# Token pieces of 512, 512 and 8 columns instead of three of 344 in the input projection of a hybrid decoder step

### What does this kernel compute?

```python
mod = jax.nn.silu(c) @ P['w_ada'] + P['b_ada']
sh1, sc1, g1, sh2, sc2, g2 = jnp.split(mod[:, None, :], 6, axis=-1)
h = _rmsnorm(x, P['norm_pre_mix']) * (1.0 + sc1) + sh1
proj = h @ P['w_in']                     # (1032 x 1024) @ (1024 x 2560)
p_rwkv, q, k, v = jnp.split(proj, _offsets((RWKV_COLS,) + SWA_SIZES), axis=-1)
y_rwkv, wkv_T, shift_T = _rwkv7(p_rwkv, shift0, wkv0, P)
...                                      # rotary, sliding-window attention, w_out, residual
ff, conv_T = _conv_ffn(h2, conv0, P)
```

### What was edited?

The projection no longer calls `product`: the same loops stand in place, and the three pieces of the tokens are columns 0 to 512, 512 to 1024 and 1024 to 1032. They go to the same three banks. The copy out of PSUM becomes two instructions, one for the two full banks and one for the eight columns of the third. All else is as it was.

```diff
-                product(n % 2, spl[:, n % 2], XS[:], (lambda k: (h_lo, k + 1)) if n == 0 else None).then_inc(proj_ready, 1)
+                for k in range(KD):
+                    if n == 0:
+                        pe.wait_ge(h_lo, k + 1)
+                    for term, (a, b) in enumerate(((0, 0), (0, 1), (1, 0))):
+                        for t, (lo, up) in enumerate(((0, T // 2), (T // 2, T), (T, N))):
+                            mm = nc.tensor.matmul(ps[:, 3 * (n % 2) + t, 0:up - lo], spl[:, n % 2, a, k * P:(k + 1) * P],
+                                                  XS[:, k, b, lo:up], start=(k == 0 and term == 0),
+                                                  stop=(k == KD - 1 and term == 2))
+                mm.then_inc(proj_ready, 1)
...
-                nc.scalar.activation(slices(PT[:, ORDER[n], PO:PW]), three(n % 2), ACT.Copy).then_inc(proj_out, 1)
+                nc.scalar.activation(PT[:, ORDER[n], PO:PO + T].rearrange("p (s t) -> p s t", s=2), ps[:, 3 * (n % 2):3 * (n % 2) + 2],
+                                     ACT.Copy)
+                nc.scalar.activation(PT[:, ORDER[n], PO + T:PW], ps[:, 3 * (n % 2) + 2, 0:NS], ACT.Copy).then_inc(proj_out, 1)
```

### What did one profiled run look like?

One profiled execution on the slowest core, in us unless ns is written; L12 is line 12 of the kernel. 1 busy time (PEld: TensorE's weight loads), 2 busy tenths in 40 slices (PEclk: granted clock), 3 DMA queues, 4 the chain that ended last, 5 costly groups with the idle time before them and its releaser, 6 DMA issues.

```text
span 1531.7 us, 28084 instructions
## 1 busy us (share of the span) xinstructions
PE 1388.9 (91%) x12232; PEld 1288.7 (84%) x12232; DVE 913.7 (60%) x1201; ACT 592.9 (39%) x814; POOL 287.6 (19%) x292
## 2 busy tenths in 40 slices
PE   4799999776778987889987999999999999999996
PEld 1699999644567877479957999999999999999996
DVE  3743333467457777752479877778777766343455
ACT  3311221365455453422255444334444434333432
POOL 0000000000022201302434333333323310020123
PEclk7899999898789999899998999999999999999998
DMA  9332111334100002013221222222112227855361
GB/s 347 132 94 80 45 42 56 105 122 164 56 3 3 4 4 67 29 58 137 78 88 38 92 74 83 83 83 83 63 63 83 83 100 256 283 165 179 114 222 70
DMA packets 60345, 150.62 MB, mean 98 GB/s; under 512 B 7144, under 2 KB 29176, under 8 KB 59312
## 3 DMA queue, kind: packets, MB, share of 16 engines
q1 hardware_dynamic: 60224, 148.84, 28.1%
HBM read 124.19 MB, written 23.02 MB: 96 GB/s over the span
## 4 chain that ended last, share of the span: by engine, by line
PE 77%; DVE 12%; ACT 6%; issue 2%; DMA 2%; SPq 1%; DVEq 0%; ACTq 0%
PE ps L711 17%; PE ps L1222 17%; PE ps L1301 16%; PE ps L1232 10%; PE ps L816 4%; DMA raw<-ada 2%; PE ps L692 2%; PE ps L1156 2%; PE ps L1125 1%; ACT S L1393 1%; PE ps L773 1%; DVE Z L2576 1%; PE ps L1045 1%; PE ps L1177 1%; ACT PR L1403 1%
## 5 line engine op out<-in xcount | busy, mean ns | idle before, releaser
L711 PE MATMUL ps<-XS,spl 128*128 128x344 f32 x1872 | 297.0, 321 | 7.3 <-DVE XS L2106 7.3
L711 PEld LDWEIGHTS ps<-XS,spl 128*128 128x128 f32 x1872 | 296.0, 189 | 7.8 <-issue 7.1
L1301 PE MATMUL ps<-XS,OPS 128*128 128x344 f32 x1056 | 169.1, 320 | 0.0
L1301 PEld LDWEIGHTS ps<-XS,OPS 128*128 128x128 f32 x1056 | 166.7, 188 | 0.6 <-DVE XS L2636 0.2
L1222 PE MATMUL ps<-XT,OPS 128*128 128x344 f32 x960 | 160.5, 319 | 0.4 <-DVE OPS L2603 0.4
L1232 PE MATMUL ps<-XS,OPS 128*128 128x344 f32 x960 | 158.4, 320 | 0.0
L1232 PEld LDWEIGHTS ps<-XS,OPS 128*128 128x128 f32 x960 | 153.2, 188 | 0.0
L1222 PEld LDWEIGHTS ps<-XT,OPS 128*128 128x128 f32 x960 | 152.3, 188 | 0.7 <-DVE OPS L2603 0.7
L2099 DVE TENSOR_TENSOR spl<-raw,spl 128x1024 fp32r<-128x1024 f32 x26 | 31.8, 1225 | 154.5 <-ACT spl L1352 154.4
L1222 PE MATMUL ps<-XS,OPS 128*128 128x344 f32 x720 | 120.3, 320 | 0.0
L2576 DVE SCALAR_TENSOR_TENSOR Z<-U,par,Z 128x1023 f32<-128x1023 f32 x88 | 113.5, 1290 | 4.2 <-ACT Z L1765 1.7
(11 more groups left out here) (376 smaller groups left out, 2255.7 us busy)
## 6 DMA issues: line engine op xcount, KB each, us to landing
raw<-ada SPq DMA_DIRECT2D x48, 512.0 KB, 5.1
raw<-up SPq DMA_DIRECT2D x34, 512.0 KB, 4.5
g_dram<-Z SPq DMA_DIRECT2D x22, 516.0 KB, 6.0
WR<-down SPq DMA_DIRECT2D x22, 512.0 KB, 4.7
WR<-down SPq DMA_DIRECT2D x11, 1024.0 KB, 4.9
raw<-w_in SPq DMA_DIRECT2D x20, 512.0 KB, 3.4
XF<-g_dram SPq DMA_DIRECT2D x28, 344.0 KB, 5.7
GR<-g_dram SPq DMA_DIRECT2D x16, 344.0 KB, 4.7
```

What stands on the lines that cost most here:

```text
L711: mm = nc.tensor.matmul(ps[:, 3 * bank_set + t, 0:SL], w[:, a, k * P:(k + 1) * P], x[:, k, b, t * SL:(t + 1) * SL], start=(k == order[0] a ...
L1301: mm = nc.tensor.matmul(ps[:, BANKS[x], 0:SL], w, v, start=(p == 0 and f == 0 and term == 0), stop=(p == PAIRS - 1 and f == 1 and term == 2))
```

### How long did it take before?

| | before |
|---|---|
| time, median of 3 runs | 1525.74 us (1525.49 to 1530.08) |
| profiled execution, its own time | 1533.47 us |
| profiled execution, span | 1531.7 us, mean granted clock 0.954 |
| TensorE matmuls, busy | 1388.9 us (91%), 12232 instructions |
| TensorE weight loads, busy | 1288.7 us (84%), 12232 instructions |
| VectorE, busy | 913.7 us (60%) |
| ScalarE, busy | 592.9 us (39%) |
| L711 matmuls of 344 columns | 1872 records, 297.0 us busy |

### Faster or slower?

The kernel now needs 3.2% more time.

With the pieces of 512, 512 and 8 columns the kernel takes 1577.91 us (median of 4 runs, 1574.28 to 1579.88) against 1527.91 us before (median of 4, 1525.49 to 1531.4): ratio 1.032, 95% interval 1.0299 to 1.034. It is 50.0 us slower.

The account below looks back on a forecast made before the run. The prediction took TensorE to bound the projection: a group grows from 467 ns to 451 + 110 = 561 ns, 94 ns more, which over 480 groups makes 45 us. It forecast 1570 us, range 1542 to 1579.

Parts of the forecast that it names:

- What bounds the stage: Projection: TensorE bounds it and ScalarE waits for TensorE, so time added to a matmul group reaches the end in full.
- the exposed weight load: Projection, each group: 8 columns can't hide a 128x128 weight load, so the short piece costs 110 ns.
- two short products elsewhere in the program: 128x128 four-byte weights: matmuls of 9 columns take 111 ns each, of 128 columns at most 130 ns each.
- The term that was mis-sized: Projection, each group: two pieces of 512 take 2 x (213.3 + 12.3) = 451 ns, with 12.3 ns per instruction.
- The strongest way to the other side: Projection: the 8 columns hide wholly, a group shrinks to 451 ns, giving back 7.5 us: 1518 us; faster had chance 0.05.

### Why was the prediction right?

The prediction was 1570 us (1542 to 1579), slower; measured are 1577.91 us. The mechanism held, and one term of the sum was too small, so the measured time lies near the upper end of the range.

- **What bounds the stage.** The prediction held that TensorE bounds the projection, so that time added to a group of three matmuls goes into the end in full. The projection grew from 229 us (55.03 to 284.08 us) to 279.1 us, and the median time by 50.0 us. ScalarE waited for TensorE before and after; its second copy out cost nothing that can be seen. From 66 us to the end of the projection a group took 472 ns before (1386 matmuls in 217.94 us) and 577 ns after (1395 in 268.15 us), 105 ns more; over 480 groups that is 50.4 us, the whole loss.
- **Main cause: the exposed weight load.** The 50 us are lost because 8 columns can't hide the 0.11 us load of the weights for the next matmul: of the 577 ns of a group, the two wide pieces take 465 and the short one with this wait 112, where 110 were forecast. Each matmul loads its 128x128 weights while the matmul before it streams. The prediction took 110 ns for this load, from two short products elsewhere in the program that cost about the same with 9 and with 128 columns, and said that 8 columns can't hide it. With the change, the load that runs beside the 8 columns and the load after it start 0.11 us apart. With weights of 32 columns for the piece that follows the 8 columns, the projection was 34.6 us shorter (244.6 against 279.1 us); with the same cut to the 8-column piece's own weights it was 278.3 us, no shorter to speak of; with 128 columns in place of 8 it was 279.0 us. So the cost hangs on the load that runs beside the short piece, not on the short piece's columns, its number of instructions or its own weights. The Trainium skill, page "TensorE: Matmul & The Clock Gate", section "LDWEIGHTS (loading the stationary operand)", gives a load the time of its columns over 1.2 in nanoseconds; an estimate by it is 107 ns for 128 columns and 27 ns for 32. The traces agree: 0.11 and 0.03 us from a load to the next behind a short piece. The 0.03 us is no clean measure of the short load, because the short piece itself takes about as long; but the 79 ns that each group with a short load saved fit the difference of the two estimates, 80 ns.
- **The term that was mis-sized: the two wide pieces.** The prediction split the 155.6 ns of a piece of 344 columns into 143.3 ns of streaming and a fixed 12.3 ns for each instruction, which made 451 ns for two pieces of 512. With the short piece left out of 23 of 24 groups, a piece of 512 took 232 ns, a pair 465 ns. Two wide pieces therefore cost nearly what three of 344 do (0.453 against 0.456 ns a column): the extra time grows with the columns and isn't a fee for each instruction. So next to nothing was saved to set against the load, and the kernel without the short piece ran at 0.9985 (0.9965 to 1.0006) of the time before. The 14 ns by which a pair was too cheap make 7 us in 480 groups. A smaller error went the other way: the prediction's 467 ns for a group before came from 257 matmuls in 40 us, a count that takes in matmuls cut by the ends of the stretch; 472 ns were measured, which takes 2 us off. Together they are the 5 us by which the loss was too small, 45 us forecast and 50.0 us measured. Most of the other 3 us between 1570 and 1577.91 us is the time before, which was 1525.74 us when the prediction was made and 1527.91 us with one more run.
- **The strongest way to the other side** was that 8 columns, whose weights are already in place, hide wholly behind their neighbours. The program gives each matmul its own load, the same weights or not, and the trace has as many loads as matmuls (1440 each); none was spared.

### What carries over to other kernels?

A matmul must stream long enough to hide the weight load of the matmul after it; here that is 0.11 us at 0.456 ns a column, some 240 columns (an estimate from these two numbers; no width between 128 and 344 was run). Below that, a narrower piece saves nothing: 8 and 128 columns cost the same here. An even split of the columns that keeps every piece above this was better here than wide pieces with a small remainder. To find what a short matmul costs in a full stream, look for short products elsewhere in the trace whose spacing does not change with their columns, and to see the loss, look at the spacing of the weight loads, not at the busy share.

### What did the runs show of the hardware that was not expected?

The time of a wide float32r piece goes with its columns, 157 ns for 344 and 232 ns for 512 at the full granted clock (the 2.4 GHz level), 0.456 and 0.453 ns a column where one column in each cycle would be 0.417. What takes the rest is not shown. The Trainium skill, page "TensorE: Matmul & The Clock Gate", section "Back-to-back issue gap", has 518 cycles for 512 columns, which is 216 ns, as the gap of an isolated matmul; no run here reached that.

A wait for weights is not recorded as idle time. It shows up as a longer record of the matmul that waits: the 512-column records average 396 ns without a short piece, 437 ns with it (0.48 us for the one that waits, 0.40 us for the other) and 399 to 401 ns when the load beside the short piece is cut to 32 columns. TensorE counts as 100% busy in all three.
